# The first two stages of a layer in another order: loads, rounding, evictions and S5 matrices interleaved otherwise, S5 outputs and gates made in the key stage

## The chip, the cores and the metric

The kernel runs on all eight cores of one Trainium2 chip, without exchange between them: each core makes 128 of the 1024 frames of the output, with queries for these, 64 frames ahead of them and the 16 meta tokens (208 columns), and keys, values and S5 states for all positions (1056 columns, so that all cores have the same work). The metric is the device time of the slowest core, in microseconds (us), from launch to the last instruction; smaller is better.

## What is computed

Two residual layers over 16 meta tokens and 1024 frames of width 1024, float32. The even layer, which the change concerns, runs two groups of heads side by side:

```python
z = _rmsnorm(h, norm_g) @ w_in                       # q | k | v | g_sb | u | g_ssm
q, k = _rmsnorm(q, q_g), _rmsnorm(k, k_g)            # per head of 64
y_sb = _stick_breaking(q, k, v) * silu(g_sb)         # w = exp(log_beta + reversed cumsum of log(1-beta))
y = gelu(_s5_scan(u, ...))                           # diagonal complex state, 32 groups of 16 channels:
                                                     # h_t = A h_(t-1) + B u_t ; Re(C h_t) + D u_t
y = y * sigmoid(y @ w_glu + b_glu)
y_ssm = y * silu(g_ssm)
return concatenate([y_sb, y_ssm]) @ w_out
```

The odd layer is grouped-query attention in a sliding window with sinks, ahead of its own output product.

## The kernel before, in words

**Products.** Weights come as tiles of 128 rows by 1024 columns (512 KB), one DMA each. A float32 product is made as three: ScalarE rounds a tile to its upper part (`round_tile`, L209), VectorE or GpSimd takes the rest (`rest_tile`, L216), and `tile_product` (L230) adds upper by upper, upper by lower and lower by upper over eight slices of the width. A tile passes through one of two staging buffers and one of three pairs of split buffers. `send_tiles` (L195), on the SP queue, issues a load when `rest_tile` has freed the staging buffer; `round_tile` also waits until the products of the tile that had the split buffers before are done.

**Orders written by hand.** The engines run in parallel and meet only in semaphores. Each stage ends at a barrier of all engines. In a stage a list named `order` names the units of TensorE's work. `Plan` and `Ring` deal the eight PSUM banks (`wide0` to `wide2`, `bank0`, `bank1`, ... in the listings) out to them in turn, so a unit's product waits until the unit that had its bank before was taken out. The order on the other engines is the order of the calls in their blocks.

**Input stage** (`input_stage`). VectorE splits x; TensorE makes the S5 inputs u (four tiles u0 to u3 in three chunks of 352 columns, keys `("u", tile, chunk)`), the mean squares of x (`("ms", j)`), the gates g_ssm and g_sb (tiles gs0 to gb3), eight weight rows w1 from transposed input matrices, first products v with the states and the D and C products z. ScalarE squares rows of x (`square_row`), makes the roots (`take_roots`), copies the inverted factors to all partitions (`keep_factor`, L498), rounds tiles and makes silu of the gates (L548). VectorE scales u (`keep_u`) and the gates (`scale_gate`), inverts the roots (`invert`), and builds the powers of A and the matrices B A^n and C A^n (`turn_inputs`, `turn_outputs`); all of these are made by the helper on L638. u goes through DRAM: ScalarE's queue saves it, GpSimd's queue reads it back in another order (`move_u`, L458). The products v are on L617, copied from w1 on L551.

**Key stage** (`key_stage`). TensorE makes v (L952) and 16 units: k of head pairs 0 and 1 in three chunks each (units 0 to 5), q of four pairs (6 to 9), k of pairs 2 and 3 (10 to 15). Each unit has a product `("mm", u)` and a head mean `("ms", u)` (L985, L986). VectorE takes a product out (`keep`, L1035), ScalarE squares it, rounds the square (L1016, L1018) and takes the root of a mean (L1027), GpSimd takes the square's rest (L932), VectorE inverts the root and scales the unit (`finish`, L1139 and L1141). Before unit 3, VectorE runs the tree of S5 states. The S5 output products (`("y", kk)`, four blocks, L966 and L969) stand at the end of the list, and block 0 gets its gelu (L1161) there.

**Attention stage** (`attention_stage`). ScalarE makes gelu of the other three blocks; TensorE turns the blocks (`turn_rows`, L1233), and VectorE copies them out. GpSimd clears the block-diagonal queries (L1483), VectorE copies the queries in (L1427). Then 12 sets of scores pass through score products (L1243), a sigmoid on ScalarE (L1359), a reversed scan on VectorE (L1436), a multiplication (L1444), transposes and products with v (L1308), and `finish` per head pair (L1464). Near the end stand the gate products with `w_glu` (`glu`, L1318), their sigmoid (`open_gates`, L1393) and the two multiplications on L1476 and L1478.

## Time and profile before

| quantity | value |
|---|---|
| runs of the kernel, us | 484.27, 501.2, 482.96; median 484.27 |
| profiled execution, us | 488.13, span 486.4 on its slowest core |
| spans of the eight cores, us | 477.3 to 486.4, mean granted TensorE clock 0.89 to 0.929 |
| TensorE (PE) busy, us (share of the span) | 405.7 (83%) |
| VectorE (DVE) busy | 341.9 (70%) |
| ScalarE (ACT) busy | 209.9 (43%) |
| GpSimd (POOL) busy | 68.3 (14%) |

The rows further down are of this one profiled execution, of its slowest core, with times in us from the start of the span. A row of a timeline has its start, its duration, the engine, the line, the operation, output and inputs by name and size, and in brackets how long the engine stood idle before it and who released it. "Clock" is the share of full speed that TensorE was granted.

### The profile page before, as it was taken

The numbers are of one execution on the slowest core, as the hardware profiler recorded it, in microseconds if no ns is written. First come the engines' busy times: TensorE is split into PE (matmuls) and PEld (weight loads), VectorE is DVE, ScalarE is ACT, GpSimd is POOL, SyncE is SP. The second block draws the span as 40 slices with busy tenths as digits, with TensorE's granted clock in tenths as the row PEclk, the third lists the DMA queues.
The fourth block names the chain that finished last, engine by engine and source line by source line (L and its number), as shares of the span: only waits on it lengthen the run. The fifth ranks groups of instructions, "written<-read, shape, count | busy, mean of one in ns | idle before, by whom it ended". The sixth has DMA issues, their size and how long they took to land. (4 is left out here: it accounts for less than half of the span.)

```text
span 486.4 us, 7627 instructions; the slowest of 8 cores (477.3 to 486.4 us)
## 1 busy us (share of the span) xinstructions
PE 405.7 (83%) x3003; PEld 367.7 (76%) x3003; DVE 341.9 (70%) x697; ACT 209.9 (43%) x378; POOL 68.3 (14%) x73
## 2 busy tenths in 40 slices
PE   0898792876979998799699878999988779899777
PEld 0898792776979998799699645566777679889467
DVE  7764778895059999555556744799935998976790
ACT  5743401325640300444432414777533456647720
POOL 1000003300220030137532110111000220000000
PEclk9999897759889999799889997899998778888868
DMA  7984258833036020013200004010008555942021
GB/s 210 327 299 140 88 177 103 199 102 122 1 37 116 35 86 1 1 44 88 88 1 0 1 26 148 0 46 1 2 1 249 211 173 174 291 142 87 1 86 44
DMA packets 16852, 48.06 MB, mean 99 GB/s; under 512 B 5504, under 2 KB 6016, under 8 KB 16672
## 3 DMA queue, kind: packets, MB, share of 16 engines
q1 hardware_dynamic: 15472, 43.24, 28.6%
q0 software_dynamic: 768, 2.16, 3.4%
q10 hardware_dynamic: 576, 2.16, 1.3%
q8 instruction: 24, 0.39, 0.3%
q14 instruction: 12, 0.10, 0.1%
HBM read 43.69 MB, written 2.69 MB: 95 GB/s over the span
## 5 line engine op out<-in xcount | busy, mean ns | idle before, releaser
L230 PE MATMUL wide<-x_hi,w_hi_a 128*128 128x352 f32 (+1 forms) x224 | 75.3, 336 | 30.4 <-DVE w_lo_a L216 30.4
L230 PE MATMUL wide<-x_lo,w_hi_a 128*128 128x352 f32 (+1 forms) x224 | 74.4, 332 | 0.0
L230 PE MATMUL wide<-x_hi,w_lo_a 128*128 128x352 f32 (+1 forms) x224 | 74.1, 331 | 0.0
L230 PEld LDWEIGHTS wide<-x_hi,w_hi_a 128*128 128x128 f32 x224 | 47.7, 213 | 31.3 <-DVE w_lo_a L216 17.8
L1139 DVE RECIPROCAL squares<-squares 128x352 f32<-128x352 f32 (+1 forms) x16 | 34.0, 2127 | 29.6 <-ACT squares L1027 29.6
L209 ACT ACTIVATE w_hi_a<-w_raw_a 128x1024 fp32r<-128x1024 f32 x32 | 33.2, 1048 | 42.1 <-DMA w_raw_a<-w_even 18.6
L230 PEld LDWEIGHTS wide<-x_hi,w_lo_a 128*128 128x128 f32 x224 | 47.8, 214 | 0.0
L230 PEld LDWEIGHTS wide<-x_lo,w_hi_a 128*128 128x128 f32 x224 | 47.8, 213 | 0.0
L216 POOL TENSOR_TENSOR w_lo_a<-w_raw_a,w_hi_a 128x1024 fp32r<-128x1024 f32 x13 | 31.2, 2409 | 70.5 <-ACT w_hi_a L209 70.5
L952 PE MATMUL wide<-w_hi_a,x_hi 128*128 128x256 f32 (+1 forms) x104 | 31.2, 300 | 7.7 <-DVE k_or_s L1035 4.6
L216 DVE TENSOR_TENSOR w_lo_a<-w_raw_a,w_hi_a 128x1024 fp32r<-128x1024 f32 x19 | 23.6, 1243 | 13.9 <-ACT w_hi_a L209 13.8
L952 PE MATMUL wide<-w_lo_a,x_hi 128*128 128x256 f32 (+1 forms) x104 | 31.1, 299 | 0.0
L952 PE MATMUL wide<-w_hi_a,x_lo 128*128 128x256 f32 (+1 forms) x104 | 30.9, 297 | 0.0
L1016 ACT ACTIVATE squares<-k_or_s 128x352 f32<-128x352 f32 x12 | 6.0, 497 | 55.7 <-DVE k_or_s L1035 55.3
L1243 PE MATMUL wide<-k_or_s,q_diagonal 128*128 128x512 f32 (+2 forms) x48 | 26.8, 688 | 3.4 <-DVE q_diagonal L1427 3.4
L952 PEld LDWEIGHTS wide<-w_hi_a,x_hi 128*128 128x128 f32 (+1 forms) x104 | 20.8, 200 | 8.2 <-DVE k_or_s L1035 4.8
L1436 DVE TENSOR_TENSOR_SCAN stick<-stick,zero 128x896 f32<-128x896 f32 (+2 forms) x12 | 25.7, 2144 | 1.2 <-ACT stick L1359 1.2
L216 DVE TENSOR_TENSOR w_lo_b<-w_raw_b,w_hi_b 128x1024 fp32r<-128x1024 f32 x16 | 20.3, 1298 | 5.5 <-ACT w_hi_b L209 5.5
L932 POOL TENSOR_TENSOR squares_lo<-squares,squares_hi 128x352 fp32r<-128x352 f32 (+1 forms) x16 | 13.8, 863 | 65.0 <-ACT squares_hi L1018 61.1
L458 POOL DMA_DIRECT2D v_or_u<-u_reorder x16 | 9.0, 571 | 84.8 <-DMA u_reorder<-uT 71.0
L952 PEld LDWEIGHTS wide<-w_hi_a,x_lo 128*128 128x128 f32 (+1 forms) x104 | 20.9, 201 | 0.0
L1655 PE MATMUL wide<-w_hi_b,split_x 128*128 128x256 f32 (+1 forms) x80 | 18.3, 324 | 3.1 <-DVE w_lo_b L216 3.1
(366 smaller groups left out, 1097.8 us busy)
## 6 DMA issues: line engine op xcount, KB each, us to landing
w_raw_a<-w_even SPq DMA_DIRECT2D x24, 512.0 KB, 4.4
w_raw_b<-w_odd SPq DMA_DIRECT2D x12, 512.0 KB, 4.9
ca<-x_rows SPq DMA_DIRECT2D x8, 512.0 KB, 10.4
w_raw_a<-w_odd SPq DMA_DIRECT2D x6, 512.0 KB, 4.9
w_raw_b<-wo_odd SPq DMA_DIRECT2D x5, 512.0 KB, 4.0
x_ring<-x_cols SPq DMA_DIRECT2D x3, 704.0 KB, 9.5
k_or_s<-x_cols SPq DMA_DIRECT2D x3, 704.0 KB, 12.8
w_raw_a<-wo_even SPq DMA_DIRECT2D x4, 512.0 KB, 8.7
```

Source lines behind the costliest of these rows:

```text
L209: act.activation(m.split[m.split_of[i]][0], m.stage[m.stage_of[i]], ACT.Copy).then_inc(m.w_hi, 1)
L216: eng.tensor_tensor(lo, m.stage[m.stage_of[i]], hi.bitcast(F32), ALU.subtract).then_inc(lo_done(m, i)[0], 1)
L230: ins = nc.tensor.matmul(out, w[:, k], x[:, k, cols], start=(k == 0 and n == 0), stop=(k == KD - 1 and n == 2))
L458: pool.dma_start(m.uj[GC * j:GC * j + GC, 8 * t0:8 * t1, :], u_dram[t0:t1].rearrange("t (g c) j s -> j c (t g) s", c=GC)[j]).then_inc(u_mo ...
L932: pool.tensor_tensor(squares_lo[:, 0:w], squares[u % 2][:, 0:w], squares_hi[u % 2][:, 0:w].bitcast(F32), ALU.subtract).then_inc(sq_split, 1)
L952: last = nc.tensor.matmul(out, x[:, k, cols], w[:, 0:2, k, :], start=(k == 0 and j == 0), stop=(k == KD - 1 and j == 2))
L1016: act.activation(squares[u % 2][:, 0:w], dst, ACT.Square).then_inc(squared, 1)
L1139: dve.reciprocal(r, r).then_inc(inverted, 1)
L1243: nc.tensor.matmul(z[:, c], qd[:, i, :], m.kT[:, i // 3, c], start=True, stop=True, skip_group_check=True)
L1436: return dve.tensor_tensor_scan(back, back, zero.broadcast_to((P, n)), first, ALU.mult, ALU.add)
L1655: last = nc.tensor.matmul(out, x[:, k, c], w[:, :, k, :], start=(first and k == ks[0] and j == 0), stop=(k == KD - 1 and j == 2), skip_gro ...
```

## The change

It has three parts.

1. *Input stage.* Tile u3 is loaded ahead of rows 4 to 8 of x; the mean squares `("ms", 1)` and the inversion of the second factors come earlier; the matrices' turns are cut into pieces (`turn_inputs` 2, 3 and 2 steps instead of 4 and 3; `turn_outputs` four of two steps behind every second gate instead of three of three behind the first three), and the scalings of u stand elsewhere among them.
2. *Key stage.* All four S5 output blocks follow the product of unit 3; their gelu, their turning (L996, was L1233), the gate products (L1006, was L1318), the sigmoid (L1082) and VectorE's copies and multiplications (L1203, L1208, L1211) and the placing of the queries (L1218) stand among units 3 to 12. `w_glu` is loaded into the place of x's ring when the last S5 product is done, and GpSimd clears the query buffers behind unit 4.
3. *Attention stage.* All of this is gone from it. Two scores come first, and the edge scores are taken out behind the second set of scores instead of the first.

Line numbers move: L638 is L644 in the changed kernel, L985 and L986 are L1022 and L1023, L1016, L1018 and L1027 are L1056, L1058 and L1067, L966 and L969 are L985 and L988.

```diff
@@ input_stage @@
-    order = [..., ("u", 0, 2), ("u", 1, 2), ("ms", 1), ("u", 2, 2), ("u", 3, 0), ("ms", 2), ("u", 3, 1), ("u", 3, 2)]
+    order = [..., ("u", 0, 2), ("ms", 1), ("u", 1, 2), ("u", 2, 2), ("ms", 2), ("u", 3, 0), ("u", 3, 1), ("u", 3, 2)]
...
             row(2)
+            row(3)
             piece(4)
             piece(5)
+            send_tiles(m, sp, 4)
+            row(4)
+            row(5)
...
-            for t in range(3, NBLK):
+            send_tiles(m, sp, 5)
+            for t in range(6, NBLK):
                 row(t)
...
             square_row(4)
-            round_tile(m, act, TILE["u3"])
             square_row(5)
             take_roots(1)
+            round_tile(m, act, TILE["u3"])
+            keep_factor(1)
+            square_row(6)
             round_tile(m, act, TILE["gs0"])
-            keep_factor(1)
-            for t in range(6, NBLK):
-                square_row(t)
+            square_row(7)
+            square_row(8)
             take_roots(2)
...
             keep_u(1, 0)
+            invert(1)
...
             rest_tile(m, dve, TILE["u3"])
-            invert(1)
+            keep_u(0, 1)
+            keep_u(1, 1)
+            keep_u(2, 0)
+            keep_u(2, 1)
...
             rest_tile(m, dve, TILE["gs0"])
-            keep_u(0, 1)
-            keep_u(1, 1)
-            keep_u(2, 0)
-            keep_u(2, 1)
             invert(2)
...
+            turn_inputs(0, 2)
             keep_u(0, 2)
             keep_u(1, 2)
             keep_u(2, 2)
             rest_tile(m, dve, TILE["gs1"])
-            turn_inputs(0, 4)
+            turn_inputs(2, 3)
             keep_u(3, 0)
+            turn_inputs(5, 2)
+            dve.nop().then_inc(ba_ready, 1)
             keep_u(3, 1)
-            turn_inputs(4, 3)
-            dve.nop().then_inc(ba_ready, 1)
             keep_u(3, 2)
             rest_tile(m, dve, TILE["gs2"])
...
-                if i == 0:
+                if i == 1:
                     dve.wait_ge(c_copied, 2)
-                if i < 3:
-                    turn_outputs(1 + 3 * i, min(3, TC - 3 * i))
+                if i % 2:
+                    turn_outputs(i, 2)
...
-            ring.wait_emptied(dve, index["z", 3])
             diag = tmp[0][0:GC, 0:G * GC].rearrange("p (g c) -> p g c", g=G)
...
             c.link(tt(diag, bc(m.ident[0:GC, 0:GC], 1, G), bc(dcol[0:GC], 2, GC), ALU.mult))
+            ring.wait_emptied(dve, index["z", 3])
@@ key_stage @@
         if i < len(units):
             order.append(("mm", i))
-        else:
-            order.append(("y", 0))
         if i > first:
             order.append(("ms", i - 1))
-    order += [("y", kk) for kk in range(1, 4)]
+        order += {first: [("y", kk) for kk in range(4)], first + 2: [("turn", 0), ("turn", 1)],
+                  first + 3: [("turn", 2)], first + 4: [("turn", 3)], first + 6: [("glu", 0), ("glu", 1)]}.get(i, [])
...
         def _(act):
+            y_late = [("y", 2), ("y", 3)]
+            for key in [k for o in order if o != late and o not in y_late
+                        for k in ((late, o) if o == ("ms", 1) else (y_late[0],) if o == ("turn", 0) else
+                                  (y_late[1],) if o == ("turn", 1) else (o,))]:
...
         def _(dve):
...
             for u in range(first + 1, len(units)):
                 keep(u)
                 finish(u - 1)
+                if u == first + 2:
+                    keep_turned(0)
+                    keep_turned(1)
+                elif u == first + 3:
+                    keep_turned(2)
+                elif u == first + 4:
+                    keep_turned(3)
+                elif u == first + 8:
+                    apply_glu()
+                elif u == first + 9:
+                    place_queries()
             finish(len(units) - 1)
@@ attention_stage @@
-            pe.wait_ge(q_placed, 2)
-            pe.wait_ge(masks_ready, 1)
             score(0)
-            for kk in range(4):
-                turn_rows(kk)
             score(1)
-            yring.wait_emptied(pe, yindex["y", 3])
             score_edges()
             for i in range(NTL + 2):
                 if i + 2 < NTL:
                     score(i + 2)
-                elif i + 2 == NTL:
-                    glu()
...
-            for kk in range(1, 4):
-                if kk >= 2:
-                    yring.wait_filled(act, yindex["y", kk - 2])
-                y_rows(m, act, kk)
-            act.preload_act_table_set("sigmoid_and_others")
...
                     break_sticks(i)
-                if i == 0:
+                if i == 1:
                     break_edges()
-                if i == NTL + 1:
-                    open_gates()
...
             finish(NPAIR - 2)
-            dve.wait_ge(glu_opened, 1)
-            c.link(dve.tensor_tensor(sg, sg, yT.rearrange("p k n -> p (k n)"), ALU.mult))
-            g = m.mix[:, 4:8, :].rearrange("p k n -> p (k n)")
-            dve.tensor_tensor(g, g, sg, ALU.mult)
             finish(NPAIR - 1)
```

TensorE in the key stage, from the end of unit 5's product on: `headmean` marks the head means of unit 4, and the next rows are the first of unit 6's product (208 columns). Before:

```order
L230 MATMUL wide1<-x_hi,w_lo_a 128x352
L985 MATMUL wide2<-squares_hi0,headmean 128x352
L986 MATMUL wide2<-squares_lo,headmean 128x352
L230 MATMUL wide2<-x_hi,w_hi_a 128x208
L230 MATMUL wide2<-x_lo,w_hi_a 128x208
```

Now:

```order
L230 MATMUL bank1<-x_hi,w_lo_a 128x352
L1022 MATMUL wide0<-squares_hi0,headmean 128x352
L1023 MATMUL wide0<-squares_lo,headmean 128x352
L996 MATMUL wide0<-ident,s5_rows 128x26 x8
L996 MATMUL wide1<-ident,s5_rows 128x26 x8
L230 MATMUL wide1<-x_hi,w_hi_a 128x208
L230 MATMUL wide1<-x_lo,w_hi_a 128x208
```

The turning of S5 blocks 0 and 1 now stands between the two, and unit 6's product has another bank, `wide1`, which a block of S5 outputs had before.

ScalarE in the key stage, behind the roots of units 1 and 2: squares of unit 3, two tiles to round, then unit 4. Before:

```order
L1018 ACTIVATE squares_hi1<-squares1 128x352
L209 ACTIVATE w_hi_a<-w_raw_a 128x1024 x2
L1016 ACTIVATE squares0<-k_or_s 128x352
L1018 ACTIVATE squares_hi0<-squares0 128x352
L1027 ACTIVATE squares1<-wide1,eps 128x352
L1016 ACTIVATE squares1<-k_or_s 128x352
L1018 ACTIVATE squares_hi1<-squares1 128x352
```

Now:

```order
L1058 ACTIVATE squares_hi1<-squares1 128x352
L209 ACTIVATE w_hi_a<-w_raw_a 128x1024 x2
L1076 ACT_TABLE_LOAD
L1076 ACTIVATE s5_rows<-wide0 26x4x8x16 x2
L1076 ACTIVATE s5_rows<-wide1 26x4x8x16 x2
L1056 ACTIVATE squares0<-k_or_s 128x352
L1058 ACTIVATE squares_hi0<-squares0 128x352
L1067 ACT_TABLE_LOAD
L1067 ACTIVATE squares1<-bank0,eps 128x352
L1056 ACTIVATE squares1<-k_or_s 128x352
L1058 ACTIVATE squares_hi1<-squares1 128x352
L209 ACTIVATE w_hi_a<-w_raw_a 128x1024
```

Four gelu instructions (two blocks, L1076, output `s5_rows`) and two table loads now stand ahead of the first root that follows; blocks 2 and 3 follow one root later.

VectorE in the input stage, from the rest of a gate's tile on: `mix` is a scaled gate, `ca` and `qT` belong to the turning of C. Before:

```order
L216 TENSOR_TENSOR w_lo_a<-w_raw_a,w_hi_a 128x1024
L638 TENSOR_TENSOR mix<-bank1,inverse_root 128x208
L216 TENSOR_TENSOR w_lo_a<-w_raw_a,w_hi_a 128x1024
L638 TENSOR_TENSOR ca<-ca,a_powers 128x16x48
L638 TENSOR_TENSOR qT<-ca,a_powers 128x768
L638 TENSOR_TENSOR ca<-ca,a_powers 128x16x48
L638 TENSOR_TENSOR s_query<-ca,a_powers 128x768
L638 TENSOR_TENSOR ca<-ca,qT 128x16x48
L638 TENSOR_TENSOR ca<-ca,s_query 128x16x48
L638 TENSOR_TENSOR mix<-wide0,inverse_root 128x208
L216 TENSOR_TENSOR w_lo_a<-w_raw_a,w_hi_a 128x1024
```

Now:

```order
L216 TENSOR_TENSOR w_lo_a<-w_raw_a,w_hi_a 128x1024
L644 TENSOR_TENSOR mix<-wide0,inverse_root 128x208
L216 TENSOR_TENSOR w_lo_a<-w_raw_a,w_hi_a 128x1024
L644 TENSOR_TENSOR ca<-ca,a_powers 128x16x32
L644 TENSOR_TENSOR qT<-ca,a_powers 128x512
L644 TENSOR_TENSOR ca<-ca,a_powers 128x16x32
L644 TENSOR_TENSOR s_query<-ca,a_powers 128x512
L644 TENSOR_TENSOR ca<-ca,qT 128x16x32
L644 TENSOR_TENSOR ca<-ca,s_query 128x16x32
L644 TENSOR_TENSOR mix<-wide0,inverse_root 128x208
L216 TENSOR_TENSOR w_lo_a<-w_raw_a,w_hi_a 128x1024
L644 TENSOR_TENSOR mix<-wide1,inverse_root 128x208
```

The first turning of C stood behind the first gate and the rest of the tile after it, and took three steps (48 columns of 16); it now stands behind the second gate, with two steps (32 columns of 16). A turning is six instructions on `ca` and temporaries.

## Rows read from the trace of the kernel before

**Rows 1.** Windows of the three stages: window, length, busy of PE, PEld, DVE, ACT, POOL, PEclk, DMA share, GB/s.
```profile
0.00:140.10 140.10, 100.93 (x722) 99.01 (x722) 90.26 (x230) 60.33 (x109) 14.64 (x33) 0.90 0.55 154
140.10:288.30 148.20, 136.66 (x976) 128.03 (x976) 104.34 (x222) 42.39 (x81) 39.41 (x28) 0.94 0.16 41
288.30:363.90 75.60, 66.49 (x695) 47.75 (x695) 57.02 (x65) 45.21 (x69) 8.80 (x5) 0.93 0.11 36
```
**Rows 2.** Timeline of DVE in the input stage.
```profile
63.74 1.01 DVE L638 TENSOR_TENSOR s_rows<-bank,inverse_root 128x320 f32<-128x320 f32 x3 [6.15 <-ACT inverse_root L498]
...
84.00 1.23 DVE L216 TENSOR_TENSOR w_lo_a<-w_raw_a,w_hi_a 128x1024 fp32r<-128x1024 f32 x1 [1.55 <-ACT w_hi_a L209]
...
102.24 0.68 DVE L638 TENSOR_TENSOR ca<-ca,a_powers 128x512 f32<-128x512 f32 x1
```
**Rows 3.** DVE's waits in the input stage: us in all, times, longest.
```profile
DVE w_lo_a L216 <- ACT w_hi_a L209: 13.8, 5, 6.2
```
**Rows 4.** Timeline of DVE in the key stage.
```profile
220.37 0.53 DVE L1035 TENSOR_TENSOR k_or_s<-wide,inverse_root 128x352 f32<-128x352 f32 x1 [3.29 <-PE wide L230]
...
258.75 0.52 DVE L1035 TENSOR_TENSOR k_or_s<-wide,inverse_root 128x352 f32<-128x352 f32 x1
...
263.76 0.52 DVE L1035 TENSOR_TENSOR k_or_s<-wide,inverse_root 128x352 f32<-128x352 f32 x1
...
281.15 0.58 DVE L1141 SCALAR_TENSOR_TENSOR k_or_s<-k_or_s,params_sb,squares 128x352 f32<-128x352 f32 x1
```
**Rows 5.** Timeline of PE and ACT at the end of the key stage.
```profile
271.98 0.43 PE L966 MATMUL wide<-ca,s_query 128*58 128x128 f32 x2
...
276.46 0.43 PE L985 MATMUL wide<-squares_hi,headmean 128*128 128x352 f32 x1 [0.75 <-POOL squares_lo L932]
...
277.66 1.28 ACT L1161 ACT_TABLE_LOAD   x1
278.95 1.20 ACT L1161 ACTIVATE s_rows<-wide 26x512 f32<-26x512 f32 x2
...
287.60 0.41 PE L969 MATMUL wide<-x_ring,u_query 128*26 128x128 f32 x4
```
**Rows 6.** Timeline of the attention stage, PE, ACT and DVE.
```profile
291.42 2.97 PE L1243 MATMUL wide<-k_or_s,q_diagonal 128*128 128x512 f32 x4 [3.41 <-DVE q_diagonal L1427]
...
299.17 0.92 ACT L1359 ACTIVATE stick<-wide 128x896 f32<-128x896 f32 x1
...
307.30 2.16 DVE L1436 TENSOR_TENSOR_SCAN stick<-stick,zero 128x960 f32<-128x960 f32 x1 [0.32 <-ACT stick L1359]
...
349.86 5.79 PE L1318 MATMUL wide<-yT,w_glu_sb 128*128 128x208 f32 x32
351.68 1.22 DVE L1444 TENSOR_TENSOR weights<-weights,stick 128x1024 f32<-128x1024 f32 x1
...
358.60 1.03 DVE L1476 TENSOR_TENSOR glu<-glu,yT 128x832 f32<-128x832 f32 x1 [0.81 <-ACT glu L1393]
...
363.33 0.37 DVE L1464 TENSOR_TENSOR mix<-mix,bank 128x208 f32<-128x208 f32 x1 [2.65 <-PE bank L1308]
```
**Rows 7.** Timeline of the other engines and of SP's queue (SPq) in the input stage.
```profile
73.77 4.85 POOL L458 DMA_DIRECT2D v_or_u<-u_reorder  x8 [71.02 <-DMA u_reorder<-uT]
...
85.25 10.54 SPq L195 DMA_DIRECT2D w_raw_a<-w_even  x3
...
93.13 1.06 ACT L209 ACTIVATE w_hi_a<-w_raw_a 128x1024 fp32r<-128x1024 f32 x1 [6.53 <-DMA w_raw_a<-w_even]
...
121.02 1.05 PE L617 MATMUL bank<-v_or_u,x_ring 128*64 128x132 f32 x8 [3.64 <-ACT x_ring L551]
```
**Rows 8.** Two windows of the input stage, columns as in rows 1.
```profile
76.00:90.00 14.00, 5.28 (x27) 5.10 (x27) 12.17 (x17) 3.67 (x4) 2.62 (x5) 0.65 1.04 123
85.30:90.50 5.20, 5.20 (x24) 5.20 (x25) 5.17 (x7) 1.29 (x2) 0.00 (x0) 0.50 1.01 162
```
**Rows 9.** DMA issues: KB each, median us from issue to landing.
```profile
w_raw_a<-w_even SPq DMA_DIRECT2D x24, 512.0 KB, 4.4
```

More of the change, by code:

```diff
@@ L542, in _ @@
                     g, i = (4, key[1]) if key[0] == "gs" else (0, key[1])
-                    if key == ("gs", 0):
-                        round_tile(m, act, TILE["gs2"])
                     if TILE["gs0"] + 3 + (i if g else i + 4) <= TILE["v1"]:
@@ L971, in _ @@
                     last.then_inc(ring.filled, 1)
+                elif key[0] == "turn":
+                    kk = key[1]
+                    ring.wait_free(pe, n)
+                    ring.wait_emptied(pe, index["y", kk])
+                    for j in range(TC):
+                        last = nc.tensor.transpose(ring.bank(n)[:, NYC * j:NYC * j + NYC], yq[kk % 2][0:NYC, j, :],
+                                                   m.ident[0:NYC, 0:NYC])
+                    last.then_inc(ring.filled, 1)
+                elif key[0] == "glu":
+                    pe.wait_ge(glu_loaded, 16)
+                    ring.wait_emptied(pe, index["turn", 3])
+                    ring.wait_free(pe, n)
+                    for i in range(2):
+                        mt = 2 * key[1] + i
+                        for k in range(4):
+                            last = nc.tensor.matmul(ring.bank(n)[:, NQ * i:NQ * i + NQ], wglu[:, k, P * mt:P * mt + P], yT[:, k, :],
+                                                    start=(k == 0), stop=(k == 3), skip_group_check=True)
+                    last.then_inc(ring.filled, 1)
                 elif key[0] == "mm":
@@ L1027, in _ @@
                     act.activation(root[u % 2][:, 0:w], ring.bank(n)[:, 0:w], ACT.Sqrt, bias=m.eps).then_inc(done, 1)
-            y_rows(m, act, 0)
+                elif key[0] == "y":
+                    kk = key[1]
+                    ring.wait_filled(act, index["y", 3] if kk else n)
+                    if kk >= 2:
+                        ring.wait_filled(act, index["turn", kk - 2])
+                    rows = yq[kk % 2][0:NYC].rearrange("p j (g e c) -> p e g j c", e=2, c=GC)
+                    for e, sem in enumerate((y_parts, ring.emptied["gelu"])):
+                        act.activation(rows[:, e], ring.bank(n)[ODD * e:ODD * e + NYC, :].rearrange(
+                            "p (g j c) -> p g j c", g=4, j=TC), ACT.Gelu_apprx_tanh).then_inc(sem, 1)
+                elif key[0] == "glu":
+                    ring.wait_filled(act, n)
+                    for i in range(2):
+                        mt = 2 * key[1] + i
+                        last = act.activation(sg[:, NQ * mt:NQ * mt + NQ], ring.bank(n)[:, NQ * i:NQ * i + NQ], ACT.Sigmoid,
+                                              bias=m.p["bglu"][:, mt:mt + 1])
+                    last.then_inc(done, 1)
+            act.preload_act_table_set("sigmoid_and_others")
         @block.vector
```

117 lines of the change are left out of this document (49 added, 68 removed).

## The prediction

> **What bounds the kernel now.** I read the busy time by stage first [rows 1]. The input stage takes 140.1 us with TensorE (PE) busy for 100.9, the key stage 148.2 with 136.7, and the stick-breaking attention 75.6 with 66.5 for PE and 57.0 for VectorE (DVE). The odd stage is not touched. Every stage ends at a barrier of all engines, so I look in each for the chain that reaches its end and add three differences.
>
> Input stage: DVE is the long chain. It stands still for 6.15 us until ScalarE (ACT) has written the last factors and for 1.55 us before the lower half of tile gs2 [rows 2]. Its waits for rounded tiles add up to 13.8 us in five, the longest 6.2, which is the one for tile u3 [rows 3]; less this one and the 1.55, 6.0 us fall into three waits among the gates.
>
> Key stage: after the S5 tree, DVE and ACT take turns on the head norms. DVE scales unit u+1 (`keep`), ACT squares it and takes the root of unit u, DVE inverts the root (`finish`), and only then scales unit u+2. One such turn takes 5.0 us (from 258.75 to 263.76), and this loop paces the second half of the stage. DVE ends it at 281.7, the stage ends at 288.3 [rows 4, 1]: in the 6.6 us between PE finishes the S5 output products, which run from 271.98 to 288.0 [rows 5].
>
> Attention: DVE's scans pace it. The second one starts at 307.30, 19.0 us after the stage's start; at the end `finish(3)` waits for PE and starts at 363.33 [rows 6].
>
> **The input stage.** Tile u3 is now loaded ahead of rows 4 to 8, whose issues wait for squares, so its rounding waits only for u(0,2)'s end on PE. The second factor product is taken one unit earlier and the second inversion stands ahead of the powers, so `keep_u(0,1)` frees its bank while PE is still busy. Of the 13.9 us that DVE waits up to 84.0 (6.2, 6.15, 1.55) I leave 3.7: 1.9 for the second roots (ACT has three row squares to make, of 1024 columns each, which take 1.06 us in a rounding [rows 7], while DVE has two scalings), 0.8 for rounding and inverting, 1.0 for cutting the input turn into three pieces instead of two. The lower half of gs2 is then done at 75.0 instead of 85.2: -10.2.
>
> Part of it is given back. The next tile, gb0, has its load issued when gs2's lower half is done, at 85.25 today, and ACT can round it only at 93.13, 7.9 us later [rows 7]. GpSimd's reordering transfers, issued from 73.77, fill the DMA engines until then: share 1.04 at 123 GB/s up to 90 [rows 7, 8], while the median weight tile lands in 4.4 us [rows 9]. These transfers follow the scalings that start at 63.74 today. Of the 12.4 us of waits ahead of those 3.3 stay, and a 3.8 us turn piece moves ahead of them (six instructions on 512 columns at 0.68 or less [rows 2]), so they start at 58.4. The reordering drains 5.4 us earlier, and gb0 lands with it, at 87.7, not 10.2 us earlier. Today the first turn of the outputs lies in that wait. In the new order it stands behind gb0's lower half, so DVE has two gates and one tile to do and then stands still from 77.0 to about 88.7, 11.7 us. With 1.3 us of smaller waits that is 13.0 against 6.0: +7.0. The last turn piece now stands behind the last gate, off the path to the weights' transposes: -3.8, and +0.6 for cutting three pieces into four. So PE's first product with the states starts at 121.0 - 10.2 + 7.0 - 3.2 = 114.6 [rows 7], and the diagonal of D, now made ahead of the last wait, saves about as much as one instruction on 512 columns, 0.7. Rounded, the stage: **-7**. Bounds: -15 if gb0 lands in 4.4 us after its issue, -2 if it is as late as today.
>
> A rule bears on this. The Trainium skill, "DMA: Bandwidth & Descriptors", section "Queues, rings and completion order", says that a DMA engine serves the queue rows that have work in turn, packet by packet; by it gb0 would get its share beside the reordering and land early, as in the second rival below. The 7.9 us against 4.4 speak against a full share.
>
> **The key stage.** (1) The S5 output products of all four blocks now stand on PE right behind the product of unit 3, ahead of unit 4's. They take 16.0 us less 0.75 of waiting and 0.5 for another product: 14.8 [rows 5]. DVE has nothing left there: today it already waits 3.29 us for unit 4's product, and starts on it at 220.37 [rows 4]. So nothing covers them: +14.9, unit 4 at 235.3.
> (2) ACT makes gelu(y0) and gelu(y1) inside that gap, but loads the root's table again before the next root, 1.28 us [rows 5], between squares and root, on the loop: +1.3.
> (3) gelu(y2) and gelu(y3) stand behind the root of unit 4, with a table load ahead and one behind. Unit 6's product reuses the bank of y2 and so waits for gelu(y2). PE stands still for about 6 us there and then starts at a low clock: 24 products of 208 columns take 5.2 us at a granted clock of 0.50, that is 1.2 GHz [rows 8], so half of that at 2.4 GHz. DVE, with two copies of turned outputs in between (0.5 us each, as its scaling of 352 columns [rows 4]), waits until 252.0 for unit 6: 1.0 + 3.6 + 1.3 for the table load back = +5.9.
> (4) Two more copies: +1.0.
> (5) The gate products of 5.8 us [rows 6] stand ahead of unit 10's product, which DVE wants while they run: +3.6, and of the sigmoid's and root's table loads one is on the loop: +1.3.
> (6) DVE's two gate operations, 1.03 us each [rows 6], and the four copies that place the queries (1.4, an estimate from 0.68 us for 512 columns [rows 2]): +3.5.
> Sum: 14.9 + 1.3 + 5.9 + 1.0 + 4.9 + 3.5 = 31.5; DVE ends the loop at 313.2. The products at the end are gone, and with them 6.6 us less 0.4 for the barrier. The stage: 31.5 - 6.2 = **+25.3**. Bounds: +19 if PE restarts at full clock and the gates hide, +31 if every insertion meets a low clock.
>
> A second rule, on (2) to (5): the Trainium skill, "ScalarE: Activation LUTs", section "What ACT_TABLE_LOAD costs", adds a drain of 1.38 us to a load of 1.28. The trace has the load from 277.66 for 1.28 and the gelu at 278.95 [rows 5], with nothing in between, so I count 1.28; by the page four exposed switches would make the stage 5.5 us longer.
>
> **The attention stage.** Today ACT starts its first sigmoid at 299.17, 10.9 us after the stage's start, behind three gelus and a table load; PE's first score products start at 291.42, behind GpSimd's zeroing and DVE's query copies, and take 3.0 us [rows 6]. Now these products can start at once and ACT at 3.2 us. From ACT's start to the second scan it is 8.1 us today, for the second scores and the edges; the same again gives 11.3 instead of 19.0. I take -7.6. From there the loop is DVE's as before. At the end the 5.8 us of gate products ahead of `turn(10)` are gone. The last weights are ready at 352.9, when PE would be about 0.9 us ahead of them [rows 6]: -4.9. The stage: **-12.5**. Bounds: -14, and -9 if the first scores take longer at a low clock.
>
> **The sum.** -7 + 25.3 - 12.5 = +5.8. The profiled execution took 488.1 us (span 486.4), so it would be 493.9. It lies 3.9 above the median of the runs shown, 484.3, and I forecast from the median: 484.3 + 5.8 = **490.1**, 1.2% slower, inside the 2% (about 9.7 us) that a measurement of this kernel can tell from no change.
>
> **Rivals.**
> *Slower by over 2%: PE falls to 1.2 GHz at every insertion.* In the key stage PE stops for y2's gelu and later for DVE; if the products of units 7, 9 and 10 also start at 0.50, each costs 2.6 us more [rows 8], 7.8 together: +13.6, 497.9. It decides from two such restarts on. For it: the clock is at 0.65 where PE is busy for 5.3 of 14 us [rows 8]. Against it: DVE, not PE, paces the loop and hides some. Chance 0.18.
> *gb0's load is not held* and lands 4.4 us after its issue: input stage -15, sum -2.2, 482.1. For it: it has a queue of its own. Against it: the 7.9 us of today. Chance 0.15.
> *Faster by over 2%: the insertions are free.* If gelu, turning and gates all fall into one engine's wait for the other, the key stage pays only 14.9 - 6.2 = +8.7: sum -10.8, 473.5. For it: DVE and ACT each stand idle during the other's part of a turn. Against it: the insertions stand inside both parts. Chance 0.07.
> *Every table switch has a drain* of the size of a load, 1.28 us, on the four exposed ones: 5.1 more, +10.9, 495.2. Against it: the gelu's start right behind its load. Chance 0.05.
> Forecast: 0.55. The range of 480 to 498 takes in the two rivals beside it and leaves the faster one out. Faster by over 2%: 0.06; within: 0.69; slower: 0.25.
>
> **What would show it.** In the profile of the changed kernel: DVE idle for some 15 us more before `keep` of unit 4; five more table loads in the key stage; unit 6's product waiting for a gelu; the key stage near 173 us and the attention near 63; in the input stage one DVE wait of about 11 us for gb0's rounding and none of 6 before it. A key stage under 160 us would make the forecast wrong, as would an input stage as long as before.

## The result and the profile after

The changed kernel takes 489.23 us (median of four runs, 488.68 to 490.04), the kernel before, with one more run beside them, 483.62. The ratio is 1.0123 with a 95% interval of 1.0095 to 1.015: 5.6 us slower, inside the 2%. The forecast was 490.1, by +5.8. One run of the kernel before (501.2 us) and some runs of the experiments fell in a slower state, in which the cores of a die show a lower granted clock: the ratios leave such runs out, and where a profile is of such a run (`input_undone`, `turn_in_gap`) two of its eight cores are longer, which hardly moves a median.

The windows of the three stages of the changed kernel, on its slowest core, columns as in [rows 1]:

```profile
0.00:132.90 132.90, 100.17 (x722) 98.56 (x723) 91.47 (x243) 60.50 (x109) 14.77 (x33) 0.92 0.58 162
132.90:306.80 173.90, 146.16 (x1040) 136.60 (x1040) 109.43 (x232) 55.29 (x97) 40.48 (x30) 0.91 0.15 41
306.80:369.40 62.60, 58.50 (x631) 39.81 (x631) 50.42 (x55) 39.31 (x58) 9.57 (x3) 0.92 0.08 27
```

Beside [rows 1] the input stage is 7.2 us shorter (132.9 for 140.1), the key stage 25.7 longer (173.9 for 148.2), the attention 13.0 shorter (62.6 for 75.6). The forecast had -7, +25.3 and -12.5. The spans differ by only 1.9 us (488.3 for 486.4), since the untouched odd stage took 118.9 on this core and 122.5 on the slowest one of before, whose mean granted clock was also lower (0.890 for 0.909). So all runs below are also compared by stages, each a median over the eight cores, in us. The key stage is counted from PE's first product of v, the attention from DVE's first instruction in it, and it ends with PE's first product of the odd stage. Each ratio is to runs of the kernel before that were made beside the experiment.

| kernel | input | key | attention | time over that of before, with interval |
|---|---|---|---|---|
| before | 139.6 | 148.3 | 77.1 | |
| changed | 133.3 | 174.1 | 63.2 | 1.0123 (1.0095 to 1.015) |
| input_only | 132.6 | 147.9 | 79.9 | no ratio |
| input_undone | 140.2 | 174.2 | 63.2 | 1.0243 (1.0126 to 1.036) |
| turn_in_gap | 131.8 | 173.5 | 63.3 | 1.0041 (0.9993 to 1.0088) |
| turns_last | 130.1 | 174.6 | 63.2 | 1.007 (1.0043 to 1.0096) |
| hold_reorder | 138.8 | 174.0 | 62.9 | 1.0186 (1.0083 to 1.0289) |
| block_late | 132.9 | 177.1 | 62.6 | 1.0165 (1.0138 to 1.0192) |
| block_each | 133.2 | 162.5 | 61.8 | 0.9865 (0.984 to 0.9889) |
| y_spread | 133.0 | 153.3 | 60.8 | 0.9617 (0.9585 to 0.9649) |
| gelu_together | 132.8 | 168.2 | 62.9 | 0.9963 (0.9942 to 0.9984) |
| no_switch | 132.2 | 171.2 | 62.6 | 1.0033 (1.0015 to 1.0052) |
| glu_last | 133.2 | 166.3 | 61.9 | 0.9909 (0.9879 to 0.9938) |
| best | 130.6 | 152.9 | 61.7 | 0.9598 (0.9574 to 0.9623) |

The input stage of the changed kernel, DVE:

```profile
58.77 0.99 DVE L644 TENSOR_TENSOR s_rows<-bank,inverse_root 128x320 f32<-128x320 f32 x3
...
74.19 1.22 DVE L216 TENSOR_TENSOR w_lo_a<-w_raw_a,w_hi_a 128x1024 fp32r<-128x1024 f32 x1
...
76.98 0.37 DVE L644 TENSOR_TENSOR mix<-wide,inverse_root 128x208 f32<-128x208 f32 x1
87.77 1.23 DVE L216 TENSOR_TENSOR w_lo_a<-w_raw_a,w_hi_a 128x1024 fp32r<-128x1024 f32 x1 [10.42 <-ACT w_hi_a L209]
```

Two of the waits of [rows 2, 3] are gone (6.15 and 1.55), and that of 6.2 for tile u3 is down to 1.01. Of the three among the gates one of 1.87 is left, for tile gb2. New are one of 2.05 us for the second roots and one of 10.42 for gb0's rounding. ACT, GpSimd and PE in the same stretch:

```profile
67.55 4.85 POOL L463 DMA_DIRECT2D v_or_u<-u_reorder  x8 [64.80 <-DMA u_reorder<-uT]
86.68 1.06 ACT L209 ACTIVATE w_hi_a<-w_raw_a 128x1024 fp32r<-128x1024 f32 x1 [9.19 <-DMA w_raw_a<-w_even]
114.39 0.73 PE L623 MATMUL bank<-v_or_u,x_ring 128*64 128x132 f32 x8 [3.34 <-ACT x_ring L557]
```

The key stage, DVE, the rows that answer to [rows 4]:

```profile
228.40 0.53 DVE L1092 TENSOR_TENSOR k_or_s<-wide,inverse_root 128x352 f32<-128x352 f32 x1 [18.10 <-PE wide L230]
231.95 2.35 DVE L1196 RECIPROCAL squares<-squares 128x352 f32<-128x352 f32 x1 [3.02 <-ACT squares L1067]
...
245.40 0.37 DVE L1092 TENSOR_TENSOR qT<-wide,inverse_root 128x208 f32<-128x208 f32 x1 [3.69 <-PE wide L230]
249.50 2.35 DVE L1196 RECIPROCAL squares<-squares 128x352 f32<-128x352 f32 x1 [3.73 <-ACT squares L1067]
...
269.92 0.52 DVE L1092 TENSOR_TENSOR k_or_s<-bank,inverse_root 128x352 f32<-128x352 f32 x1 [3.69 <-PE bank L230]
273.34 1.45 DVE L1196 RECIPROCAL squares<-squares 128x208 f32<-128x208 f32 x1 [2.90 <-ACT squares L1067]
...
305.95 0.58 DVE L1198 SCALAR_TENSOR_TENSOR k_or_s<-k_or_s,params_sb,squares 128x352 f32<-128x352 f32 x1
```

PE's start on unit 6's product, behind the gelu of y2:

```profile
240.51 0.51 PE L230 MATMUL wide<-x_hi,w_hi_a 128*128 128x208 f32 x1 [6.58 <-ACT s_rows L1076]
```

And the attention stage, which answers to [rows 6]:

```profile
306.86 3.33 PE L1302 MATMUL wide<-k_or_s,ca 128*128 128x512 f32 x4 [4.65 <-PEq L923]
310.28 0.92 ACT L1398 ACTIVATE stick<-wide 128x896 f32<-128x896 f32 x1 [6.17 <-PE wide L1305]
318.14 2.13 DVE L1454 TENSOR_TENSOR_SCAN stick<-stick,zero 128x960 f32<-128x960 f32 x1
362.49 1.22 DVE L1462 TENSOR_TENSOR weights<-weights,stick 128x1024 f32<-128x1024 f32 x1
368.84 0.37 DVE L1482 TENSOR_TENSOR mix<-mix,bank 128x208 f32<-128x208 f32 x1 [4.35 <-PE bank L1369]
```

The first sigmoid starts 3.5 us after the stage's start, the second scan 11.3 us after it (19.0 before), and the last `finish` 5.1 us after the last weights, where it was 10.4.

### The profile page after: what moved, and what is told of

Same layout as the page of the kernel before. It is cut to its first block and busy times, and to the rows that moved or that the text cites. A ratio compares the mean times of both kernels' runs of the same rounds, so it can differ in the third digit from the quotient of the medians.

```text
span 488.3 us, 7649 instructions; the slowest of 8 cores (482.6 to 488.3 us)
## 1 busy us (share of the span) xinstructions
PE 400.4 (82%) x3003; PEld 361.7 (74%) x3003; DVE 341.5 (70%) x709; ACT 216.7 (44%) x383; POOL 70.3 (14%) x73
## 5 line engine op out<-in xcount | busy, mean ns | idle before, releaser
L230 PE MATMUL wide<-x_hi,w_hi_a 128*128 128x352 f32 (+1 forms) x216 | 72.4, 335 | 30.7 <-DVE w_lo_a L216 24.1
L230 PE MATMUL wide<-x_lo,w_hi_a 128*128 128x352 f32 (+1 forms) x216 | 70.9, 328 | 0.0
L230 PE MATMUL wide<-x_hi,w_lo_a 128*128 128x352 f32 (+1 forms) x216 | 70.7, 327 | 0.0
L230 PEld LDWEIGHTS wide<-x_lo,w_hi_a 128*128 128x128 f32 x216 | 45.7, 212 | 0.0
L230 PEld LDWEIGHTS wide<-x_hi,w_lo_a 128*128 128x128 f32 x216 | 45.6, 211 | 0.0
L216 POOL TENSOR_TENSOR w_lo_a<-w_raw_a,w_hi_a 128x1024 fp32r<-128x1024 f32 x13 | 33.3, 2566 | 66.1 <-ACT w_hi_a L209 66.1
L1056 ACT ACTIVATE squares<-k_or_s 128x352 f32<-128x352 f32 x12 | 6.0, 496 | 64.2 <-DVE k_or_s L1092 64.0
L1302 PE MATMUL wide<-k_or_s,ca 128*128 128x512 f32 (+2 forms) x48 | 26.5, 686 | 4.6 <-PEq L923 4.6
L1454 DVE TENSOR_TENSOR_SCAN stick<-stick,zero 128x896 f32<-128x896 f32 (+2 forms) x12 | 25.7, 2142 | 3.7 <-ACT stick L1398 3.7
L230 PE MATMUL bank<-x_hi,w_hi_a 128*128 128x352 f32 (+1 forms) x72 | 23.6, 327 | 2.3 <-DVE w_lo_a L216 2.3
L230 PE MATMUL bank<-x_hi,w_lo_a 128*128 128x352 f32 (+1 forms) x72 | 23.2, 323 | 0.0
L230 PE MATMUL bank<-x_lo,w_hi_a 128*128 128x352 f32 (+1 forms) x72 | 23.1, 321 | 0.0
## 6 DMA issues: line engine op xcount, KB each, us to landing
k_or_s<-x_cols SPq DMA_DIRECT2D x3, 704.0 KB, 12.5
```

What stands on the lines that cost most here:

```text
L216: eng.tensor_tensor(lo, m.stage[m.stage_of[i]], hi.bitcast(F32), ALU.subtract).then_inc(lo_done(m, i)[0], 1)
L230: ins = nc.tensor.matmul(out, w[:, k], x[:, k, cols], start=(k == 0 and n == 0), stop=(k == KD - 1 and n == 2))
L1056: act.activation(squares[u % 2][:, 0:w], dst, ACT.Square).then_inc(squared, 1)
L1302: nc.tensor.matmul(z[:, c], qd[:, i, :], m.kT[:, i // 3, c], start=True, stop=True, skip_group_check=True)
L1454: return dve.tensor_tensor_scan(back, back, zero.broadcast_to((P, n)), first, ALU.mult, ALU.add)
```

## The experiments

**Do the parts add?** `input_only` is the kernel before with the changed `input_stage` and nothing else, `input_undone` the changed kernel with the old one.

> The kernel before with the input stage of the change alone. Theory (three terms that simply add): the input stage gains its 6 to 7 us and nothing follows from it, so about 483.6 - 6.5 = 477; the key stage keeps its 148 us, the attention its 77. Rival (the gain is given back at the next wait, because the key stage's first tiles or the S5 tree set its end): 482 to 484, with a key stage of 152 or more.

> The changed kernel with the input stage of before. Theory: the loss of the key stage less the gain of the attention alone, 489.2 + 6.5 = 495.7. Rival (the parts depend on each other, for instance because a later start of the key stage hides a part of the insertions): 491 or less.

The input and the key stage add. The input stage is 132.6 us long with the old rest (133.3 with the new one) and 140.2 undone, the key stage stays at 147.9 and 174.2. `input_undone` lies at 1.0243, 5.8 us above the changed kernel (expected 6.5), but with an interval of 1.0126 to 1.036, too wide to show it. The times of `input_only` (480.32 to 488.85, beside 485.41 to 491.99 for the kernel before) spread too far for a ratio; there only the stages speak. One of them did not stay: the attention takes 79.9 us, where it took 77.1 before. It has two lengths in either kernel: 76.9 to 78.5 us on seven cores of the kernel before and three of `input_only`, 79.9 to 80.3 on the others. On core 0 of `input_only` (77.2) and core 1 (79.9) the granted clock shows the difference:

```profile
300.00:320.00 20.00, 18.10 (x202) 12.32 (x200) 19.79 (x16) 16.26 (x25) 4.75 (x2) 0.98 0.09 28
```

```profile
300.00:320.00 20.00, 19.45 (x158) 12.46 (x158) 18.20 (x17) 16.52 (x25) 3.53 (x2) 0.86 0.08 27
```

So 2.8 of the 7 us gained were lost again in the profiled execution, in a stage that the edit does not touch. Why more cores were slow there stays open.

**What fills or shortens the wait for gb0?** Two edits of the changed kernel. `hold_reorder` delays GpSimd's transfers; `turn_in_gap` puts DVE's work into the wait.

```diff
+            wait_tile_loaded(m, pool, TILE["gb0"])
             move_u(0, NU)
```

```diff
                 scale_gate(key)
+                if i == 1:
+                    dve.wait_ge(c_copied, 2)
+                    turn_outputs(1, 2)
+                    turn_outputs(3, 2)
                 if rest <= TILE["v1"]:
                     rest_tile(m, dve, rest)
-                if i == 1:
-                    dve.wait_ge(c_copied, 2)
-                if i % 2:
+                if i % 2 and i > 3:
                     turn_outputs(i, 2)
```

> The changed kernel, but GpSimd issues its first reordering transfers only when tile gb0 has landed. Theory (these transfers hold gb0 back): gb0 lands 4.4 us after its issue, near 80.5 instead of 86, and VectorE's wait falls from 10.4 to 4 or 5; the transfers then run beside the loads of gb1 to gb3, which come later, so the whole gains 0 to 4 us (485 to 489). Rival (something else makes gb0 late, its own issue or a busy queue): gb0 lands at 85 or later all the same.

> The changed kernel, but the first two turns of the S5 output matrices (8.2 us of VectorE) stand ahead of the lower half of tile gb0, in the 10.4 us in which VectorE waits for its rounding. Theory (the wait is set by the load, so work put into it is free): wait 10.4 -> about 2, PE's first product with the states 5 to 6 us earlier, about 483.7. Rival (VectorE's work is not what the gates wait for, but the loads behind gb0): 487 or more.

DVE and ACT in `hold_reorder`, on core 0 as in the changed kernel:

```profile
80.14 1.06 ACT L209 ACTIVATE w_hi_a<-w_raw_a 128x1024 fp32r<-128x1024 f32 x1 [2.73 <-DMA w_raw_a<-w_even]
81.23 1.23 DVE L216 TENSOR_TENSOR w_lo_a<-w_raw_a,w_hi_a 128x1024 fp32r<-128x1024 f32 x1 [3.97 <-ACT w_hi_a L209]
94.89 1.22 DVE L216 TENSOR_TENSOR w_lo_a<-w_raw_a,w_hi_a 128x1024 fp32r<-128x1024 f32 x1 [6.88 <-ACT w_hi_a L209]
```

The cause is shown: with the transfers out of its way gb0 is there at 80.1 instead of 86.7, and DVE waits 3.97 us instead of 10.42. The expectation for the whole, a gain of 0 to 4 us, was wrong: the transfers, now all 16 in one go from 80.35, meet the loads of gb1 to gb3, the wait comes back as 6.88 us at gb2, and the stage is 5.5 us longer. The time says less (1.0186 for 1.0123, with an interval of 1.0083 to 1.0289).

DVE in `turn_in_gap`, on core 0:

```profile
88.62 1.22 DVE L216 TENSOR_TENSOR w_lo_a<-w_raw_a,w_hi_a 128x1024 fp32r<-128x1024 f32 x1 [4.40 <-ACT w_hi_a L209]
95.72 1.23 DVE L216 TENSOR_TENSOR w_lo_a<-w_raw_a,w_hi_a 128x1024 fp32r<-128x1024 f32 x1 [4.18 <-ACT w_hi_a L209]
99.17 1.23 DVE L216 TENSOR_TENSOR w_lo_a<-w_raw_a,w_hi_a 128x1024 fp32r<-128x1024 f32 x1 [1.93 <-ACT w_hi_a L209]
103.37 1.23 DVE L216 TENSOR_TENSOR w_lo_a<-w_raw_a,w_hi_a 128x1024 fp32r<-128x1024 f32 x1 [2.70 <-ACT w_hi_a L209]
```

The wait falls to 4.40 us, but three of the next four tiles bring 4.18, 1.93 and 2.70 back, where the changed kernel had 1.87 in all, and the stage gains only 1.5 us of the 5 to 6 expected (the time, at 1.0041, has an interval too wide to say more). DVE ran ahead of the loads. So I moved the two turns that were left behind the last gate as well (`if i == 7: turn_outputs(5, 2); turn_outputs(7, 2)`):

> As turn_in_gap (two turns of the S5 output matrices in VectorE's wait for gb0), but the other two turns stand behind the last gate instead of between the gates. turn_in_gap has shown that the loads behind gb0 take the time back while turns stand between the gates. Theory (the turn ahead of gate gb2 is what the bank of the last gates and so the weights' transposes wait for): these transposes start 4 us earlier, near 106 instead of 110, and the input stage ends at 128 to 130 instead of 133; about 485. Rival (the loads set the gates' end): 132 or more.

Now the last gate is scaled at 107.19 instead of 109.61 and the products with the states start at 111.97 instead of 114.39 (each on its slowest core); the stage takes 130.1, so 3.2 us are gained where 3 to 5 were expected. The key stage was 0.5 us longer in it, and the whole gained 2.6 us (1.007 for 1.0123; the two intervals just touch).

**Is the block of S5 products expensive by its size or by its place?** Three edits. `block_late` moves the four blocks one unit on:

```diff
-        order += {first: [("y", kk) for kk in range(4)], first + 2: [("turn", 0), ("turn", 1)],
+        order += {first + 1: [("y", kk) for kk in range(4)], first + 3: [("turn", 0), ("turn", 1)],
...
```

`y_spread` cuts each block into its four pieces (`("part", kk, i)` is a piece that needs no bank of its own in the plan) and lays them behind the products of units 4 to 10; `block_each` uses the same code with one whole block behind units 4, 5, 6 and 7. Both also make the gelus in two pairs and move the gate products to the end, as `glu_last` below, so their whole gain over the changed kernel is not that of the grain alone; the two differ from each other in the grain and in where gelus and turns stand:

```diff
+BEHIND_PRODUCT = {4: [("part", 0, 0)], 5: [("part", 0, 1), ("part", 0, 2)], 6: [("y", 0), ("part", 1, 0)],
+    7: [("part", 1, 1), ("part", 1, 2), ("y", 1)], 8: [("part", 2, 0), ("part", 2, 1), ("part", 2, 2)],
+    9: [("turn", 0), ("turn", 1), ("y", 2), ("part", 3, 0)], 10: [("part", 3, 1), ("part", 3, 2), ("y", 3)],
+    12: [("turn", 2), ("turn", 3)]}
+BEHIND_MEAN = {15: [("glu", 0)], 16: [("glu", 1)]}
...
-                  first + 3: [("turn", 2)], first + 4: [("turn", 3)], first + 6: [("glu", 0), ("glu", 1)]}.get(i, [])
+        order += BEHIND_MEAN.get(i, [])
```

> The changed kernel with its block of four S5 products one unit later, behind unit 4's product and unit 3's head mean instead of ahead of them (turns and gelus one unit later too). Theory (a block of 14.7 us stops VectorE wherever it stands, less the room in one turn, 0.9 us): VectorE waits about 13 to 14 us before unit 5's keep and 3.3 before unit 4's, 488. Rival (the block was costly because VectorE had nothing left just there): 480 or less.

> The changed kernel with the 16 pieces of the S5 output products (0.92 us each) spread over units 4 to 10 instead of standing in one block ahead of unit 4; gelu in two pairs behind the roots of units 6 and 10, the gate products at the end, and the two gate multiplications at the start of the attention stage, where VectorE waits for the first sigmoid. The second S5 output buffer lies in the place of the last keys. Theory (the 14.8 us are a matter of place, since VectorE paces the loop and TensorE has room in each turn): VectorE waits about 1 us before unit 4's keep beyond the 3.3 of before and not 18, the key stage takes 150 to 156 us instead of 174, the whole 467 to 472. Rival (TensorE becomes the bound as soon as pieces stand between the units, since its order ties each product to the head mean before it): key stage 165 or more, 480 or more.

> As y_spread, but in whole blocks of 3.7 us, one behind each of the products of units 4 to 7, with the gelus behind the roots of units 5 and 6. Theory (TensorE is late by what a block exceeds the room in a turn): TensorE late by about 3, 1, 2 and 2 us before the keeps of units 5 to 8, so 5 us or so over y_spread, 470 to 473. Rival (only the place ahead of unit 4 was bad, the grain does not matter): 467 or less.

DVE in `block_late`:

```profile
213.48 0.52 DVE L1092 TENSOR_TENSOR k_or_s<-wide,inverse_root 128x352 f32<-128x352 f32 x1 [3.29 <-PE wide L230]
232.46 0.52 DVE L1092 TENSOR_TENSOR k_or_s<-bank,inverse_root 128x352 f32<-128x352 f32 x1 [13.89 <-PE bank L230]
...
274.80 0.52 DVE L1092 TENSOR_TENSOR k_or_s<-bank,inverse_root 128x352 f32<-128x352 f32 x1 [9.36 <-PE bank L230]
```

The block stops DVE for 13.89 us where it now stands, as expected: its 14.8 less some 0.9 of room. The key stage is 3.0 us longer than in the changed kernel, where 1 us less was expected (the times, 1.0165 and 1.0123, can't be told apart), for another reason: the last turned block is copied one unit later, at 261.57, the gate products wait for it, and their first half takes 5.89 us, from 262.19 on, at a granted clock of 0.50, where the changed kernel's took 2.99; DVE waits 9.36 us for unit 10 instead of 3.69.

DVE in `y_spread`, and its key stage as a window (its slowest core, columns as in [rows 1]):

```profile
212.26 0.52 DVE L1107 TENSOR_TENSOR k_or_s<-wide,inverse_root 128x352 f32<-128x352 f32 x1 [3.29 <-PE wide L230]
...
217.51 0.53 DVE L1107 TENSOR_TENSOR k_or_s<-wide,inverse_root 128x352 f32<-128x352 f32 x1 [0.15 <-PE wide L230]
...
246.37 0.52 DVE L1107 TENSOR_TENSOR k_or_s<-wide,inverse_root 128x352 f32<-128x352 f32 x1 [1.48 <-PE wide L230]
...
249.98 1.45 DVE L1211 RECIPROCAL squares<-squares 128x208 f32<-128x208 f32 x1 [3.10 <-ACT squares L1076]
...
253.35 0.53 DVE L1107 TENSOR_TENSOR k_or_s<-wide,inverse_root 128x352 f32<-128x352 f32 x1 [0.56 <-PE wide L230]
```

```profile
133.00:286.00 153.00, 139.82 (x1042) 130.23 (x1043) 107.92 (x239) 52.76 (x95) 40.52 (x30) 0.98 0.18 46
```

Of the 14.8 us none is left ahead of unit 4: the wait is the 3.29 of before, and all later waits for products add up to 2.2 us. PE's head means are late twice more, and with them two roots: 3.10 us instead of 1.48 in the row of 249.98 and 2.01 instead of 1.23 a unit before, 2.4 together. So the pieces still cost some 4.6 us of the 14.8, about 10 less than the block. The stage takes 153.3, 20.8 less than in the changed kernel; 7.8 of these `glu_last` gains without any spreading. With the products of before at the end of the stage gone (6.2 us), 153.3 for 148.3 says that all insertions together still cost some 11 us, where they cost 31.5 to 32 in the changed kernel. PE did the same products in 139.8 us instead of 146.2, at a granted clock of 0.98 instead of 0.91. The whole is 466.48 us, half a microsecond below the 467 to 472 expected.

`block_each` cost 12.0 us more than that (0.9865 for 0.9617), not 5. Each block makes the next head mean late (DVE waits 4.24 us for each of the roots of units 3 and 4), and a second wait joins in, which I had not counted: the ring gives the banks of y0 and y2 to unit 7's product and head mean, so PE stands still for their gelus (3.25 and 2.22 us, releaser `s_rows L1085`), and DVE behind it, for unit 7's product and then for its root:

```profile
241.03 0.38 DVE L1107 TENSOR_TENSOR qT<-wide,inverse_root 128x208 f32<-128x208 f32 x1 [4.22 <-PE wide L230]
255.53 1.45 DVE L1211 RECIPROCAL squares<-squares 128x208 f32<-128x208 f32 x1 [6.85 <-ACT squares L1076]
```

**The smaller terms, one by one.** `gelu_together` gives the outputs four buffers (`yq`, two of them where the last keys come) and lets each gelu follow its own block; `no_switch` leaves out the gelu and the sigmoid, and the same instructions copy; `glu_last` moves the gate products and their sigmoid to the end and the multiplications into the attention stage.

```diff
-                    ring.wait_filled(act, index["y", 3] if kk else n)
-                    if kk >= 2:
-                        ring.wait_filled(act, index["turn", kk - 2])
-                    rows = yq[kk % 2][0:NYC]...
+                    ring.wait_filled(act, n)
+                    rows = yq[kk][0:NYC]...
```

```diff
-... ACT.Gelu_apprx_tanh
+... ACT.Copy
-... ACT.Sigmoid
+... ACT.Identity
```

```diff
-                  first + 3: [("turn", 2)], first + 4: [("turn", 3)], first + 6: [("glu", 0), ("glu", 1)]}.get(i, [])
+                  first + 3: [("turn", 2)], first + 4: [("turn", 3)],
+                  len(units) - 1: [("glu", 0)], len(units): [("glu", 1)]}.get(i, [])
```

> The changed kernel with four buffers for the S5 outputs (two of them in the place of keys that come later), so that ScalarE makes all four gelus in TensorE's block of S5 products. Theory (term 3 of the sum: unit 6's product waits for y2's gelu, and one pair of table loads is exposed): VectorE's wait for unit 6 (3.7 us) and one table load (1.3) go, 489.2 - 5 = 484. Rival (the wait moves to another place, as unit 4 or 5 starts late): 487 or more.

> The changed kernel with the gelu and the sigmoid of the key stage left out: the same ScalarE instructions copy (the sigmoid adds its bias), so that the key stage needs no other table than the root's until its end. Theory (four exposed loads of 1.28 us with no drain): 489.2 - 5.2 = 484. Rival (each switch also has a drain of the size of the load): 489.2 - 10 = 479. If the loads were hidden: 489.

> The changed kernel with the gate products at the end of the key stage (one half ahead of the last head mean, one behind it), their sigmoid behind the last root, and the two gate multiplications at the start of the attention stage, where VectorE waits 3.75 us for the first sigmoid. Theory (terms 5 and 6 of the sum): the wait for unit 10's product (3.7), one table load (1.3) and the multiplications (2.0) go, less some 0.5 at the end: 489.2 - 6.5 = 482.7. Rival (the end of the stage pays for products and sigmoid): 487 or more.

In `gelu_together` unit 6 is taken out without a wait, and the next root is waited for as before:

```profile
241.74 0.37 DVE L1089 TENSOR_TENSOR qT<-wide,inverse_root 128x208 f32<-128x208 f32 x1
244.41 2.35 DVE L1193 RECIPROCAL squares<-squares 128x352 f32<-128x352 f32 x1 [2.30 <-ACT squares L1066]
```

The key stage is 5.9 us shorter; 5 were expected, and term (3) less its copies is 5.1. The whole gained 7.7 us (0.9963 for 1.0123), 1 more than the three stages show.

`no_switch` gained 4.4 us (1.0033 for 1.0123), 5.2 were expected. Its cores fall into two groups: on four the key stage takes 168.1 to 169.9 us, on the other four 172.5 to 172.8 (the changed kernel: 173.0 to 174.6 on all). Windows of core 0 and then of core 2, columns as in [rows 1]:

```profile
235.80:255.90 20.10, 20.05 (x97) 19.40 (x98) 9.86 (x13) 5.74 (x11) 6.81 (x5) 0.50 0.35 105
249.50:255.10 5.60, 5.60 (x28) 5.54 (x28) 2.75 (x4) 1.31 (x3) 3.00 (x2) 0.50 0.62 169
```

```profile
239.30:255.00 15.70, 13.05 (x112) 12.30 (x111) 7.72 (x10) 6.30 (x12) 7.72 (x6) 1.00 0.27 102
249.50:255.10 5.60, 3.58 (x29) 3.40 (x28) 3.39 (x5) 2.02 (x4) 3.43 (x3) 1.00 0.13 50
```

Unit 6's product starts at 235.8 on both. On core 0 PE goes on at 0.50, that is 1.2 GHz, to 255.9; on core 2 it is back at 1.00 from 239.3 on. On the four cores of the first group the switches are worth 4.7 to 6.2 us, each against the same core of the changed kernel: four loads of 1.28 are 5.1. The 10 us of a drain at each were reached on no core.

`glu_last` gained 10.3 us (0.9909 for 1.0123), more than the 6.5 expected: 7.8 in the key stage, where 3.69, 1.42 and 2.05 us (7.2) went, and 1.3 in the attention. The multiplications there cost nothing: they lie in the wait for the first sigmoid, of which 0.74 us are left. The 1.3 us come with the clock, and were not part of the expectation. On every core of the changed kernel the attention starts at a granted clock of 0.50 (on core 0 from 306.8 to 310.3), and the first sigmoid starts 3.4 us after the stage's start. In `glu_last` it starts after 1.8 us on four cores (a clock of 1.00 from 299.0 to 302.5 on core 0) and after 2.6 to 3.0 on the others. The half microsecond put down for the end did not show.

**The best of both.** `best` is `y_spread` with the input stage of `turns_last`.

> y_spread with the input stage of turns_last. Theory (the stages add): 466.5 - 3 = 463.5, with an input stage of 130, a key stage of 153 and an attention stage of 61. Rival (the earlier start is lost in the key stage, whose first tiles come no sooner, as its 0.5 us more in turns_last may be a sign of): 466.

465.51 us (0.9598, 0.9574 to 0.9623). The stages did as expected (130.6, 152.9, 61.7), but the time can't be told from that of `y_spread`, since the intervals overlap. Either is 4% faster than the kernel before.

## Why the prediction was right, step by step

The range of 480 to 498 takes in three of the four rivals' times (497.9, 482.1, 495.2), so the time alone would not tell the forecast from them; the steps do. By the medians over the cores the three stages changed by -6.3, +25.8 and -13.9 us, and by the slowest cores as follows.

- *Input stage, -7: measured -7.2.* The scalings start at 58.77 (58.4 worked out), gs2's lower half is done at 75.4 (75.0), and gb0 holds DVE until 87.77 (88.7), so 10.42 us and not 11.7. Of the waits ahead of it, the one for the second roots is 2.05 (1.9); the smaller ones among the gates are 1.87 (1.3). PE's first product with the states starts at 114.39 (114.6). That the reordering transfers hold gb0 back was an inference from one row; `hold_reorder` shows it (80.1 for 86.7). The rival with a gb0 that isn't held falls. The Trainium skill, "DMA: Bandwidth & Descriptors", section "Queues, rings and completion order", has the DMA engines take turns between queues packet by packet; as I had drawn that out, gb0 would have landed early beside these transfers, and it did not.
- *Term (1), +14.9: measured 18.10 for 3.29 before unit 4, +14.8.* `block_late` (13.89 us where the block then stands) and `y_spread` (3.29 as before) show that it is the block as one piece.
- *Term (2), +1.3:* the wait for the next root is 3.02 for 1.60, +1.4.
- *Term (3), +5.9:* 3.69 before unit 6, 1.43 more before its root (3.73 for 2.30) and 0.92 for two copies, 6.0. PE stood still for 6.58 us (about 6), and the granted clock at the restart was 0.56 from 240.5 to 245.2. `gelu_together` takes the waits away.
- *Term (4), +1.0:* two copies delay the next keep by 0.4 each, 0.8.
- *Term (5), +4.9:* 3.69 before unit 10 and 1.42 more before the root (2.90 for 1.48), 5.1; `glu_last` takes it away.
- *Term (6), +3.5:* 2.0 for the gates and 1.4 for the queries, 3.4.
- *Attention, -12.5: measured -13.0.* 7.7 at the start (7.6) and 5.3 at the end (4.9).
- *The profiled execution, 493.9: measured 490.04.* The three stages changed by 5.5 us, but the untouched odd stage was 3.6 us shorter on the slowest core. That the forecast was made from the median of the runs, and not from the profiled one, kept this out of it.

Two statements were off. I announced five more table loads in the key stage; there are six more, the last one the sigmoid's for the attention, hidden behind DVE's last two scalings. And the 3.7 us of waits that I left ahead of gs2 have none for the rounding of u3, of which 1.01 us stayed; gs2's lower half was still done only 0.4 us later than worked out.

The rival of a drain at each switch falls: in term (2) the load adds 1.4 us, and `no_switch` gives back 4.7 to 6.2 us for four on the cores that are not slowed by their clock. The drain that the Trainium skill, "ScalarE: Activation LUTs", section "What ACT_TABLE_LOAD costs", adds to each load is not seen here.

The rival of a low clock at every insertion did not come true as a cost: units 7, 9 and 10 of the changed kernel cost no more than worked out. But its mechanism exists. Unit 9's product does start at a low clock (0.50 from 254.8 to 258.2), and DVE takes it out without a wait; and in `no_switch` it made some 4 us of difference between cores.

The insertions were not free, against the third rival. `y_spread` shows that their largest part, the S5 products, can be had for about a third of its cost (4.6 of 14.8 us), if each piece is no larger than the room in a turn of the loop.

## What to carry to other kernels

Where two engines take turns, a block inserted on the third costs its own length less the room in that turn (13.89 of 14.8 us in `block_late`, all 14.8 in the changed kernel, where there was no room). The room exists once per turn: the block cost 14.8 us as one piece and some 4.6 in pieces of 0.92. With four pieces of 3.7 us the key stage was 9.2 us longer than with the small ones; how much of this is the grain alone is not shown, since PE also waited 5.5 us for the banks of two gelus.

A wait is worth filling only if what comes next isn't waiting for the same source: the 10.4 us before gb0 were set by loads, and work put into it came back as waits for the next loads. Read the waits behind the one that is removed.

Work that moves across a barrier is paid where it goes, and the gain there is read from that stage's own chain: stage by stage, the sum came within 1 us (5.5 for 5.8).

## What the runs showed of the hardware

The granted clock depends on whether PE is kept going. With the pieces spread, PE's mean in the key stage was 0.98 instead of 0.91, and PE was busy for 6.3 us less with the same products. After a stop of 3.9 us in `no_switch` the same program came back to full speed 3.5 us after the restart on core 2 and only 20 us after it on core 0. The cores of one execution differ so in other places too: the old attention took 77 us on some and 80 on others, with granted clocks of 0.98 and 0.86 in the same 20 us.

A weight load issued beside GpSimd's reordering transfers lands 6.5 us later than without them (rounded at 86.7 instead of 80.1). With the transfers held until that load has landed, the next loads were late instead (the wait of 6.88 us for gb2), and the stage lost 5.5 us.
